# Two and six channel blocks of a projection unit in its two slots, in place of four and four

## The diff under test

The slots that hold a projection chunk take other parts of it: the even slot blocks 0 and 1 in place of 0 to 3, the odd slot blocks 2 to 7 in place of 4 to 7. In each slot one half of its blocks stands ahead of the suffix sum and the other half behind it: one and one in the even slot, three and three in the odd one.

```diff
                         m = 9 + u // 2
-                        ks = range(0, 4) if u % 2 == 0 else range(4, 8)
+                        ks = range(0, 2) if u % 2 == 0 else range(2, 8)
                         part, chunk = GC_ + (m - 9) // 3, (m - 9) % 3
-                        project(m, part, chunk, ks[0:2])
+                        project(m, part, chunk, ks[0:len(ks) // 2])
                     else:
                         project(21 + u - NU, BC_, u - NU)
                     if 1 <= u <= NU:
                         suffix(u - 1)
                     if u < NU:
-                        project(m, part, chunk, ks[2:4])
+                        project(m, part, chunk, ks[len(ks) // 2:])
```

## The program it belongs to

```python
p = h @ w_in                                   # 1024 input channels, 8 parts of 512
z = einsum('bqhd,bkhd->bhqk', q, k) * 64**-0.5 + b_sb
log_keep = where(mask, log_sigmoid(-z), 0.0)
after = cumsum(log_keep, axis=3, reverse=True) - log_keep
a = where(mask, exp(log_sigmoid(z) + after), 0.0)
o = einsum('bhqk,bkhd->bqhd', a, v)
```

## The kernel as it stood

| | |
|---|---|
| median of 3 runs | 1004.09 us (999.03 to 1004.98) |
| profiled execution, its own time | 999.74 us |
| its span in the trace | 998.0 us |
| TensorE (PE) busy | 897.9 us, 90% of the span |
| VectorE (DVE) busy | 594.0 us, 60% |
| GpSimd (POOL) busy | 407.8 us, 41% |
| ScalarE (ACT) busy | 367.6 us, 37% |
| mean granted TensorE clock | 0.97 of full |

### One profiled run, no edit

The page is one execution under the profiler, slowest core; times in us unless marked ns, Lnnn a source line. Parts: engine busy times, 40 slices in busy tenths (PEclk is TensorE's granted clock), DMA queues, the critical chain, the costliest instruction groups (busy, mean ns, idle before and its releaser), DMA issues.

```text
span 998.0 us, 15508 instructions
## 1 busy us (share of the span) xinstructions
PE 897.9 (90%) x3961; PEld 502.7 (50%) x3961; DVE 594.0 (60%) x851; ACT 367.6 (37%) x703; POOL 407.8 (41%) x234
## 2 busy tenths in 40 slices
PE   1799986999999869999998799999987999998996
PEld 0557653545685534455855344658453445443441
DVE  2444788886427778754187787542886975121343
ACT  6211353753203536522045466211464652111111
POOL 1016553772254637713455476144654770100000
PEclk9989998999999989999999799999998999899998
DMA  8967537575278666652786566637965647345210
GB/s 333 329 208 266 156 106 233 189 233 168 66 246 271 204 207 189 200 198 79 245 274 208 186 203 188 191 98 249 279 200 180 221 149 251 95 148 187 80 43 22
DMA packets 127907, 189.10 MB, mean 189 GB/s; under 512 B 9664, under 2 KB 50669, under 8 KB 127808
## 3 DMA queue, kind: packets, MB, share of 16 engines
q1 hardware_dynamic: 96608, 172.27, 52.2%
q10 hardware_dynamic: 31200, 15.73, 5.7%
HBM read 179.49 MB, written 8.49 MB: 188 GB/s over the span
## 4 chain that ended last, share of the span: by engine, by line
PE 36%; issue 28%; POOL 21%; SPq 7%; DMA 4%; DVE 2%; POOLq 1%; ACT 0%; DVEq 0%
PE ps L1052 36%; POOL prod L465 18%; SPq L340 3%; SPq L332 3%; POOL later_lo L472 2%; DMA ring<-in_w_ada_dram 2%; DMA ring<-in_cache_k_dram 1%; SPq L300 1%; DMA hT<-in_w_out_dram 1%; DMA out_dram<-oT 0%; DVE zd L927 0%; POOLq L462 0%; DVE oT L1042 0%; DVE zb L793 0%; DVE sp_lo L859 0%
## 5 line engine op out<-in xcount | busy, mean ns | idle before, releaser
L1052 PE MATMUL ps<-hT,wsl 128*128 128x344 f32 x1344 | 429.8, 461 | 0.5 <-issue 0.3
L465 POOL TENSOR_TENSOR prod<-ring,qb 128x1024 f32<-128x1024 f32 x128 | 311.5, 2441 | 225.2 <-DVE qb L782 148.5
L1052 PEld LDWEIGHTS ps<-hT,wsl 128*128 128x128 f32 x1344 | 248.0, 191 | 139.8 <-issue 32.5
L927 DVE TENSOR_REDUCE zd<-prod 128x16 f32<-128x1024 f32 x128 | 154.9, 1210 | 40.9 <-POOL prod L465 40.9
L492 ACT ACTIVATE sp<-sp 128x512 f32<-128x512 f32 (+3 forms) x192 | 100.5, 524 | 174.1 <-DVE sp L841 170.6
L472 POOL TENSOR_TENSOR later_lo<-later,later_hi 128x512 fp32r<-128x512 f32 (+3 forms) x80 | 86.7, 1084 | 178.0 <-ACT later_hi L492 177.9
L841 DVE TENSOR_SCALAR sp<-ps,bsb 128x512 f32<-128x512 f32 (+3 forms) x96 | 58.7, 612 | 102.7 <-PE ps L1052 102.1
L1052 PE MATMUL ps<-ring,apad 128*8 128x512 f32 x512 | 73.1, 641 | 30.0 <-ACT apad L492 23.6
L859 DVE TENSOR_TENSOR sp_lo<-sp,sp_hi 128x512 fp32r<-128x512 f32 (+3 forms) x96 | 65.8, 685 | 19.6 <-ACT sp_hi L492 18.5
L1052 PE MATMUL ps<-hT,xy 128*128 128x512 f32 x160 | 73.0, 599 | 0.5 <-DMA hT<-in_w_out_dram 0.3
L847 DVE SCALAR_TENSOR_TENSOR sp<-ps,bsb,sp 128x512 f32<-128x512 f32 (+3 forms) x96 | 59.1, 615 | 18.8 <-ACT sp L492 17.8
(11 more groups left out here) (211 smaller groups left out, 865.9 us busy)
## 6 DMA issues: line engine op xcount, KB each, us to landing
ring<-in_cache_k_dram SPq DMA_DIRECT2D x256, 256.0 KB, 3.0
ring<-in_cache_v_dram SPq DMA_DIRECT2D x256, 256.0 KB, 3.0
wsl<-in_w_in_dram ACTq DMA_DIRECT2D x30, 512.0 KB, 5.2
ring<-in_w_ada_dram SPq DMA_DIRECT2D x6, 2048.0 KB, 11.7
xy<-in_x_prompt_dram SPq DMA_DIRECT2D x2, 2048.0 KB, 10.5
out_dram<-oT SPq DMA_DIRECT2D x8, 512.0 KB, 4.3
ring<-in_x_prompt_dram SPq DMA_DIRECT2D x8, 512.0 KB, 4.7
hT<-in_w_out_dram SPq DMA_DIRECT2D x5, 512.0 KB, 5.9
```

What stands on the lines that cost most here:

```text
L465: pool.tensor_tensor(prod[:, t % 2].rearrange("p (j c) -> p j c", j=2), kring[:, t % 4], qb[:, t // 16].unsqueeze(1).to_broadcast([P, 2, H ...
L927: v.tensor_reduce(zd[:, t // 16, :, r:r + 2], prod[:, t % 2].rearrange("p (j h d) -> p h j d", j=2, h=NH), AX_X, ALU.add)\
L1052: return nc.tensor.matmul(out, l, r, start=start, stop=stop, skip_group_check=True)
```

## On the chip

The kernel now needs 0.86% more time.

| | before | after |
|---|---|---|
| median | 1003.59 us (7 runs, 999.03 to 1004.98) | 1012.02 us (7 runs, 1008.99 to 1014.47) |
| ratio, 95% interval | | 1.0086 [1.0064, 1.0108] |
| profiled execution, its own time | 999.74 us | 1009.65 us |
| its span | 998.0 us | 1007.9 us |
| PE busy | 897.9 us | 904.4 us |

The account below looks back on a forecast made before the run. The prediction took TensorE to bound the loop, with short waits between. A loss of 3.6 us against 2.0 us of relief gave 1.6 us a group, 6.4 us over four groups: 1011 us, range 1001 to 1021 us.

Parts of the forecast that it names:

- TensorE's work stays, only waits can change: In the loop TensorE is busy 31.5 of 40 us (520 to 560 us); its whole work stays, only its waits can change.
- One block ahead of the scores, four from suffix sum to suffix sum: Even slot's page values, scores and outputs start one block (0.6 us) later; four channel blocks remain between neighbouring suffix sums.
- Each bound wait for later_lo grows by up to 0.6 us: Odd-slot suffix sums waiting for GpSimd's later_lo, in the chain from their own scores, each wait up to 0.6 us longer.
- Six bound odd slots of twelve in a group, 3.6 us: By the timeline, six of twelve odd slots in a group are bound, costing 3.6 us; the others have slack.
- Four to six tenths back at value pages and av, 2.0 us a group: Even-slot waits ahead of the scores, for value pages and av, each shrink 0.4 to 0.6 us, some 2.0 us a group.
- Together 1.6 us a group, 1011 us: Sum of loss and relief over the kernel: four groups times 1.6 us is 6.4 us, giving 1011 us.
- The way to the other side: GpSimd's product, not the scores, holds later_lo back; waits ahead of scores shrink in full: 8 us lower, near 996 us.

## Looking back

### Why the prediction was right

The main cause of the measured outcome, 1.0086 [1.0064, 1.0108] of the time before, is the place of the even slot's scores against the suffix sum of the odd slot behind them. The chain from a unit's scores through VectorE, ScalarE and GpSimd to the matmul on later_lo in the suffix sum has a latency that the change leaves alone, 7.05 us both before and after for unit 20 of group 2. TensorE waits inside it, and what it does behind it is added in full: 3.82 us before, 4.41 us after, 4.97 us with yet another block moved. A block that moves from inside the latency to behind it costs its 0.6 us wherever TensorE ends up waiting for this chain. Below, the step of a unit is the time from the start of its scores to the start of the next even slot's scores, in the profiled executions.

- **TensorE's work stays, only waits can change.** Held: there are 3961 matmuls on both sides, and the mean granted clock is 0.97. One step of the profiled execution ran at a lower clock, which is no wait, and took some 1.7 us more. One block ahead of the scores, four from suffix sum to suffix sum: held as well. With exactly this order, but every chunk of the projection ending where it did before, the kernel took 1010.73 us, 1.009 [1.0055, 1.0125], so the chunk's later end has no part in the loss that can be measured.
- **Each bound wait for later_lo grows by up to 0.6 us.** The loss is there, the place is not. For unit 20 of group 2 the wait named in front of later_lo was 0.85 us before and 0.84 us after; what grew was the way from the eight matmuls ahead of it to sp_hi, the first matmul of the suffix sum, by 0.47 us, and the whole step by 0.59 us.
- **Six bound odd slots of twelve in a group, 3.6 us.** Nearly held in its sum, not in its count. Over the four groups the steps of units 0, 6, 12, 14, 16, 18 and 20 grew by 14.3 us; less the 1.7 us of the lower clock that is 3.2 us a group. In group 1 the steps that grew are those opened by the scores of units 0, 6, 12, 14, 16, 18 and 20, by 0.82, 0.58, 0.72, 0.57, 0.32, 0.32 and 0.57 us. The first of these varies: in group 3 it shrank by 0.33 us. The two of 0.32 us are half a block, since VectorE was still busy with a SiLU step of 2.02 or 2.30 us when the scores came and so hid about 0.3 us of the delay; in group 0 it hid all of it, and these two steps did not grow. The page that bears on this is the Trainium skill, "Perfetto Trace Analysis", section Optimization Strategy: find the gaps of the engine that matters, which semaphore they wait on, and how to make that dependency start sooner. The traces here agree; the dependency that had to start sooner was the scores, and it started 0.6 us later.
- **Four to six tenths back at value pages and av, 2.0 us a group.** Held roughly: the named waits for both fell from 10.5 to 4.3 us, 1.5 us a group, and the steps of units 2, 4, 8 and 10 together shrank by 1.3 us a group. The clean part is the step of unit 8, 0.41 to 0.60 us shorter in all four groups, where av had been waited for; the other three vary from run to run: the step of unit 4 of group 1 shrank by 1.39 us, and in the kernel with the same order and the chunks' ends of before it grew by 0.37 us. The part of the value pages is not settled: with only the scores moved one block later and the page values left in place, the wait for them fell as well, from 6.5 to 2.5 us.
- **Together 1.6 us a group, 1011 us.** Measured 1012.02 us, 8.4 us over the median before, where the sum had 6.4 us. The steps of the profiled execution sum to 9.2 us more, of which 1.7 us are the one step at a lower clock. Without it that is 3.2 less 1.3, 1.9 us a group: both terms were set too high, 3.6 and 2.0 us, and the two misses in part cancel.
- **The way to the other side**, slack because GpSimd's product holds later_lo back, did not occur: in a late step (unit 20 of group 2) GpSimd had been idle for 3.24 us when later_hi released it. There is such slack, but it is VectorE's, in two steps of a group, half a block deep in three groups and a whole one in group 0.

The opposite shift does not contradict this, though its gain is not clear of noise. With six blocks in the even slot and two in the odd one the kernel took 998.81 us, 0.9972 [0.9944, 1.0]. It gains less than the change loses: in the two steps with VectorE's SiLU earlier scores bring nothing (11.14 and 11.15 us), and the waits for value pages and av grew from 10.5 to 17.2 us. With no block in the even slot and eight in the odd one it took 1036.94 us, 1.0363 [1.032, 1.0406]; the late steps at full clock take 12.0 us in three of the groups, another block more.

Still open: how much the later page values are worth alone. With only the scores moved one block later the kernel took 1022.51 us, but that also cut a block off into a run of its own, so it does not price them.

### What to carry to other kernels

When work is moved between slots of a software pipeline, write the sequence of the bounding engine down and look at distances, not at the balance of the slots: here the filler between the suffix sums stayed four blocks, and what moved was the producer of a long chain. Put filler behind the producer (inside the latency of its chain) and not ahead of it, until the waits ahead of the producer or another engine take over; both did when the shift was turned round. Such a loss need not show in the wait that the profile names; compare the latency and the tail behind it. Count as bound only what another engine doesn't hide, by the idle time in front of the first consumer, and look at what a run of like matmuls costs when it is cut in two, some 0.2 us a cut here.

### What the runs showed of the hardware

What a block of matmuls takes depends on what stands around it. One block of 344 columns between page values and scores took 0.78 us, start to start, while a block inside a long run took 0.6 us (32 matmuls in 9.52 us). In the changed kernel a lone block between scores and the suffix sum took 0.42 us (612.22 to 612.64), so a short run does not always cost more.

A lower clock lengthened single steps, and waits alone did not decide it. In the changed kernel the step of unit 14 of group 2 took 13.06 us, against 11.41 us in the run whose TensorE has the same order, with the clock at 1.00. TensorE had stood for 0.81 us ahead of sp_hi at 580.90 and for 0.73 us ahead of later_lo at 582.50, and just behind these the granted clock was at the lower of its two levels (0.50 is 1.2 GHz; columns as in the rows of stretches above):

```profile
583.00:584.00 1.00, 1.00 (x4) 0.65 (x3) 0.63 (x2) 1.00 (x2) 1.00 (x1) 0.72 0.12 29
584.00:585.00 1.00, 1.00 (x3) 0.52 (x3) 1.00 (x3) 0.62 (x2) 0.76 (x1) 0.50 0.90 340
585.00:586.00 1.00, 1.00 (x3) 0.22 (x1) 1.00 (x3) 0.56 (x2) 0.36 (x1) 0.50 0.48 184
586.00:587.00 1.00, 1.00 (x5) 0.30 (x4) 1.00 (x1) 0.46 (x1) 1.00 (x2) 0.57 0.90 262
```

The run with the same order had the same two waits in the same place, and its clock stayed at 1.00 over the whole step:

```profile
582.12 0.49 PE L1052 MATMUL ps<-sp_hi,ntri 128*128 128x512 f32 x1 [0.82 <-ACT sp_hi L492]
...
583.71 0.44 PE L1052 MATMUL ps<-later_lo,nones 128*128 128x384 f32 x1 [0.73 <-POOL later_lo L472]
...
576.43:587.84 11.41, 9.86 (x46) 4.91 (x42) 8.46 (x13) 7.09 (x13) 6.69 (x4) 1.00 0.58 195
```

The Trainium skill, "TensorE: Matmul & The Clock Gate", section What's actually happening, has the clock at only these two levels, 1.2 and 2.4 GHz, by how busy TensorE has recently been; the rows of full microseconds agree on the levels, and the 0.72 and 0.57 are stretches with a change inside. Why the clock fell in one of the two executions and not in the other, the traces here do not settle. Nor does the mean clock tell the kernels apart: with eight blocks in the odd slot, where the waits are longest, it was 0.962 to 0.971 in four executions, and 0.966 to 0.974 in the seven of the kernel before beside them.
